# Diagonal and neighbour scores as element products summed by ones; own homes for the last four weight slabs

**Profile.** One profiled execution on the slowest core, in us unless ns is written; L12 is line 12 of the kernel. 1 busy time (PEld: TensorE's weight loads), 2 busy tenths in 40 slices (PEclk: granted clock), 3 DMA queues, 4 the chain that ended last, 5 costly groups with the idle time before them and its releaser, 6 DMA issues.

```text
span 301.6 us, 3864 instructions; the slowest of 8 cores (298.6 to 301.6 us)
## 1 busy us (share of the span) xinstructions
PE 294.5 (98%) x1538; PEld 251.0 (83%) x1538; DVE 199.7 (66%) x231; ACT 133.3 (44%) x159; POOL 1.3 (0%) x7
## 2 busy tenths in 40 slices
PE   8999999999999999999999999999999999999992
PEld 8788888888888888988888888888888888888861
DVE  0699879959997448466445767695566956523663
ACT  2998555231525525626545322433232450504563
POOL 0000000000000000001000000000000000000000
PEclk9999999999999999999999999999999999999999
DMA  6994473422056364384474322454451709440361
GB/s 134 314 312 158 163 190 103 137 73 72 0 127 206 101 195 141 108 230 143 148 234 130 125 76 72 136 193 69 154 147 62 202 9 239 166 154 2 90 189 70
DMA packets 12833, 42.00 MB, mean 139 GB/s; under 512 B 1552, under 2 KB 2832, under 8 KB 12816
## 3 DMA queue, kind: packets, MB, share of 16 engines
q1 hardware_dynamic: 12528, 41.24, 45.6%
q10 hardware_dynamic: 288, 0.52, 0.9%
HBM read 41.23 MB, written 0.52 MB: 138 GB/s over the span
## 4 chain that ended last, share of the span: by engine, by line
PE 91%; DMA 5%; ACT 1%; DVE 1%; issue 0%; SPq 0%; ACTq 0%
PE BW L870 29%; PE BZ L848 11%; PE BZ L892 7%; PE BY L1014 4%; PE BX L939 4%; PE BY L967 4%; PE BX L905 4%; PE BX L803 4%; PE BX L848 4%; PE BY L803 4%; PE BW L848 4%; PE BW L803 4%; PE BX L892 4%; DMA kT<-w_units 3%; DMA F_own<-w_first 2%; PE BY L957 2%
## 5 line engine op out<-in xcount | busy, mean ns | idle before, releaser
L530 DVE TENSOR_TENSOR w_lo<-w_raw,w_hi 128x1024 fp32r<-128x1024 f32 x52 | 63.2, 1223 | 49.5 <-ACT w_hi L356 48.4
L356 ACT ACTIVATE w_hi<-w_raw 128x1024 fp32r<-128x1024 f32 x52 | 55.1, 1060 | 43.1 <-DMA w_raw<-w_units 10.4
L870 PE MATMUL BW<-v_hi,h_hi 128*128 128x512 f32 x128 | 51.8, 405 | 0.0
L870 PE MATMUL BW<-v_lo,h_hi 128*128 128x512 f32 x128 | 50.0, 391 | 0.0
L870 PE MATMUL BW<-v_hi,h_lo 128*128 128x512 f32 x128 | 49.9, 390 | 0.0
L409 ACT ACTIVATE v_pre<-BW,rin 128x512 f32<-128x512 f32 x14 | 9.7, 691 | 61.2 <-PE BW L870 61.2
L870 PEld LDWEIGHTS BW<-v_lo,h_hi 128*128 128x128 f32 x128 | 24.0, 188 | 5.3
L870 PEld LDWEIGHTS BW<-v_hi,h_lo 128*128 128x128 f32 x128 | 24.1, 189 | 4.4
L870 PEld LDWEIGHTS BW<-v_hi,h_hi 128*128 128x128 f32 x128 | 24.1, 188 | 4.2
L390 ACT ACTIVATE FS<-FS 128x1024 f32<-128x1024 f32 x8 | 8.5, 1063 | 19.7 <-DVE FS L581 19.5
L591 DVE TENSOR_TENSOR_SCAN FS<-FS,zero 128x896 f32<-128x896 f32 x8 | 16.2, 2020 | 0.3
(11 more groups left out here) (193 smaller groups left out, 538.5 us busy)
## 6 DMA issues: line engine op xcount, KB each, us to landing
w_raw<-w_units SPq DMA_DIRECT2D x60, 512.0 KB, 4.7
rinB<-gains SPq DMA_DIRECT2D x3, 512.0 KB, 6.9
kT<-w_units SPq DMA_DIRECT2D x3, 512.0 KB, 8.9
w_raw<-w_first SPq DMA_DIRECT2D x7, 192.0 KB, 11.2
kT<-x_t SPq DMA_DIRECT2D x2, 512.0 KB, 9.2
v_own<-x_t SPq DMA_DIRECT2D x1, 512.0 KB, 11.8
S<-x_t SPq DMA_DIRECT2D x1, 512.0 KB, 11.0
Q<-x_t SPq DMA_DIRECT2D x1, 512.0 KB, 12.5
```

The source lines that it names most:

```text
L356: act.activation(split_target(unit, w_hi, v_hi), raw(n), ACT.Copy).then_inc(hi_ready, 1)
L530: dve.tensor_tensor(split_target(unit, w_lo, v_lo), raw(n), split_target(unit, w_hi, v_hi).bitcast(f32), ALU.subtract).then_inc(lo_ready, 1)
L870: mm = pe.matmul(BW[:, t % 2 * HALF:(t % 2 + 1) * HALF], x[:, k, tile], w[:, cols], start=(k == 0 and i == 0), stop=(k == KT - 1 and i == ...
```

**Timings so far.**

| | before |
|---|---|
| time, median of 3 (us) | 303.96 (303.73 to 304.43) |
| profiled execution, time / span of slowest core (us) | 303.36 / 301.6 |
| spans of cores 0 to 7 (us) | 298.6, 301.2, 299.6, 301.6, 300.0, 298.6, 301.1, 299.0 |
| TensorE / VectorE / ScalarE busy, share of the span | 98% / 66% / 44% |
| VectorE in 200 to 222 us: busy of 22.0 us | 14.45 |
| ScalarE `w_hi<-w_raw` 128x1024, one (us) | 1.06 |
| VectorE `w_lo<-w_raw,w_hi` 128x1024, one (us) | 1.22 |
| VectorE two-input product 128x512, one (us) | 0.68 |
| VectorE `K` from `F_own` (L663) ends; next `m_lo` (L658) runs (us, core 3) | 203.24; 204.43 to 205.12 |
| from the last transposes (`L1037`) to the last pair of output products (us): core 3 | 287.51 to 295.65 = 8.14 |
| the same, core 0 | 285.94 to 292.76 = 6.82 |

**Reference program.**

```python
h = rmsnorm(x, norm_g)
proj = einsum('btd,de->bte', h, w_in)          # pool_in, pool_gate, q, f_logit, i_in, rec_gate: 1024 columns each
y_pool = causal_multiscale_pool(pool_in, pool_w, pool_scale) * silu(pool_gate)
f = lb + (1 - lb) * sigmoid(f_logit)
# 8 heads of 128: k = 1 - f, v = i_in, q = silu(q)
S_t = diag(f_t) S_{t-1} + k_t v_t^T ;  o_t = S_t^T q_t
# inside a block: o_t = sum_s A[t,s] v_s,  A[t,s] = sum_d q[t,d] k[s,d] prod_{s<r<=t} f[r,d]
y_rec = rmsnorm_per_head(o) * rec_norm_g * silu(rec_gate)
out = rmsnorm(x + concat(y_pool, y_rec) @ w_out) * final_norm_g
```

**Modification.** The diagonal: VectorE forms K*Q for all eight heads (`KQ[0]`), ScalarE and VectorE split it into high and low parts (`kq_hi`, `kq_lo`, in the place that `y_hi`, `y_lo` take later), and TensorE multiplies a 128x128 matrix of ones in fp32r by them, 512 columns at a time; every row of `T1` then holds the sums over channels. The neighbours (`level(2)`) are done the same way from a product of 512 columns (`KQ[1]`). The product Q*F_own moves from behind level 1 to behind level 0. The last four slabs (`OUT[12:]`) leave the ring: the first is loaded into `FS[0]`, the others into column ranges of `kT`, each as soon as the states that read the range are done. At the start `rin`'s reciprocal is put ahead of one split.

```diff
--- before.py
+++ after.py
@@ -58,8 +58,8 @@
     + [("evac", 5), ("chain", 5), ("split", ("V", 1, 2)), ("F", 6, 0, 7), ("turn", 5), ("F", 6, 7, 8), ("evac", 6), ("chain", 6), ("split", ("V", 1, 3)),
        ("F", 7, 0, 7), ("turn", 6), ("F", 7, 7, 8),
        ("evac", 7), ("chain", 7), ("V", 1, 0, 0, 8)]
-    + own("pw", 0, 1) + [("pgain",), ("pwout",), ("V", 1, 1, 0, 2), ("turn", 7), ("keys",), ("V", 1, 1, 2, 8), ("tok", 4)]
-    + own("rg", 0, 1) + [("level", 0), ("state", 1, 1), ("V", 1, 2, 0, 4), ("level", 1), ("V", 1, 2, 4, 8), ("level", 2)]
+    + own("pw", 0, 1) + [("pgain",), ("pwout",), ("V", 1, 1, 0, 2), ("turn", 7), ("keys",), ("V", 1, 1, 2, 8), ("tok", 4), ("pairs", 0)]
+    + own("rg", 0, 1) + [("level", 0), ("state", 1, 1), ("V", 1, 2, 0, 4), ("level", 1), ("pairs", 1), ("V", 1, 2, 4, 8), ("level", 2)]
     + own("rg", 2, 3, 4) + [("state", 1, 2), ("tok", 5), ("V", 1, 3, 0, 4), ("level", 3), ("V", 1, 3, 4, 8)]
     + own("rg", 5) + [("level", 4)] + own("rg", 6, 7) + [("rgout",), ("state", 1, 3), ("V", 1, 4, 0, 4), ("level", 5), ("V", 1, 4, 4, 8)]
     + out(0, 1, 2) + [("state", 1, 4), ("level", 6), ("V", 1, 5, 0, 4), ("level", 7), ("V", 1, 5, 4, 8)]
@@ -105,8 +105,8 @@
 EARLY = [("F", 3), ("V", 0, 0), ("F", 4), ("V", 0, 1), ("V", 0, 2)]
 SPLITS = EARLY + [step[1] for step in STEPS if step[0] == "split"]
 SPLIT_AT = {unit: n for n, unit in enumerate(SPLITS)}
-LATE = SPLIT_AT[OUT[13]]
-assert SPLITS[LATE:] == OUT[13:]
+LATE = SPLIT_AT[OUT[12]]
+assert SPLITS[LATE:] == OUT[12:]
 
 
 def build_program(nc, x_t, x_own, w_first0, w_first, w_units, gains, ident_in, masks_in, rcount_in, out_ap):
@@ -158,6 +158,7 @@
         ident = sb("ident", [P, P])
         masks = sb("masks", [P, len(LEVELS), P // 2])
         rcount = sb("rcount", [P, len(WINDOWS), HALO])
+        ones_r = sb("ones_r", [P, P], f32r)
         eps = sb("eps", [P, 1])
         zero = sb("zero", [P, 1])
         lbm = sb("lbm", [P, HEADS])
@@ -185,6 +186,8 @@
         gain = rinB
         SIG = FS[2]
         y_hi, y_lo = (t[:, :, P:2 * P] for t in (h_hi, h_lo))
+        kq_hi, kq_lo = y_hi, y_lo
+        KQ = (FS[1][:], FS[0][:, 0:HALF])
         ones = region[:, 0:P]
 
         kT_flat = kT[:].rearrange("p a n -> p (a n)")
@@ -204,7 +207,7 @@
         x_half_loaded = sem("x_half_loaded")
         first_loaded = [sem(f"first_loaded{k}") for k in range(KT)]
         w_loaded = [sem(f"w_loaded{i}") for i in range(RAW)]
-        late_loaded = [sem(f"late_loaded{i}") for i in range(3)]
+        late_loaded = [sem(f"late_loaded{i}") for i in range(4)]
         gain_loaded = sem("gain_loaded")
         xres_loaded = sem("xres_loaded")
         out_stored = [sem(f"out_stored{h}") for h in range(2)]
@@ -223,6 +226,7 @@
         rgate_step, rgate_ready = sem("rgate_step"), sem("rgate_ready")
         tok_turned, tok_hi, tok_lo = sem("tok_turned"), sem("tok_hi"), sem("tok_lo")
         hb_step, sum_ready, mean_ready, d_ready, dhi_ready, dlo_ready = sem("hb_step"), sem("sum_ready"), sem("mean_ready"), sem("d_ready"), sem("dhi_ready"), sem("dlo_ready")
+        onesr_ready, kq_ready, kq_high, kq_low = sem("onesr_ready"), sem("kq_ready"), sem("kq_high"), sem("kq_low")
         at_zero, k_ready, tree = sem("at_zero"), sem("k_ready"), sem("tree")
         lvl_done, at_ready = sem("lvl_done"), sem("at_ready")
         o_done, osq_ready, oss_ready, orms_ready = sem("o_done"), sem("osq_ready"), sem("oss_ready"), sem("orms_ready")
@@ -238,9 +242,15 @@
 
         def raw(n):
 
-            if n >= LATE:
-                return kT_flat[:, (n - LATE) * KT * P:(n - LATE + 1) * KT * P]
+            if n > LATE:
+                return kT[:, :, (n - LATE - 1) * 2 * P:(n - LATE) * 2 * P]
+            if n == LATE:
+                return FS[0][:]
             return w_raw[:, n % RAW * KT * P:(n % RAW + 1) * KT * P]
+
+        def like_raw(target, n):
+
+            return target.rearrange("p (h n) -> p h n", h=GROUP) if n > LATE else target
 
         def split_target(unit, ring, values):
 
@@ -271,6 +281,9 @@
         def pair_half(b, m, which):
             return b.rearrange("p (n two m) -> p n two m", two=2, m=m)[:, :, which, :]
 
+        def pair_slots(t, j):
+            return t[:, 0:KT if j == 0 else KT // 2, :]
+
         def pair_total(m, which):
             return TOT[m].rearrange("p (n two) -> p n two", two=2)[:, :, which:which + 1]
 
@@ -278,6 +291,10 @@
 
         @block.sync
         def _(sp):
+            def load_late(i):
+                home, source = raw(LATE + i), w_units[LATE + i]
+                sp.dma_start(home, source.rearrange("p (h n) -> p h n", h=GROUP) if i else source).then_inc(late_loaded[i], 16)
+
             def load_gain(j):
                 sp.dma_start(gain[:], gains[j].partition_broadcast(P)).then_inc(gain_loaded, 16)
 
@@ -291,7 +308,7 @@
                 if n < RAW:
                     sp.wait_ge(flo_ready, (3, 6, 8)[n])
                 elif n >= LATE:
-                    sp.wait_ge(s_done, 2 * PT)
+                    continue
                 else:
                     sp.wait_ge(hi_ready, n - RAW + 1)
                     sp.wait_ge(lo_ready, n - RAW + 1)
@@ -310,7 +327,14 @@
                 if unit == OUT[6]:
                     sp.wait_ge(tok_turned, 6)
                     sp.dma_start(tok[:], x_own).then_inc(xres_loaded, 16)
-                sp.dma_start(raw(n), w_units[n]).then_inc(late_loaded[n - LATE] if n >= LATE else w_loaded[n % RAW], 16)
+                sp.dma_start(raw(n), w_units[n]).then_inc(w_loaded[n % RAW], 16)
+                if unit == OUT[7]:
+                    sp.wait_ge(kq_low, 2)
+                    load_late(0)
+                if unit in (OUT[8], OUT[9], OUT[11]):
+                    late = {OUT[8]: 1, OUT[9]: 2, OUT[11]: 3}[unit]
+                    sp.wait_ge(s_done, PT + 2 * late)
+                    load_late(late)
             sp.wait_ge(fin_ready[1], 1)
             sp.dma_start(out_ap[:, HALF:D], og[:, HALF:D]).then_inc(out_stored[1], 16)
             for h in range(2):
@@ -353,11 +377,13 @@
                     act.wait_ge(v_done, TT)
                 elif unit[2]:
                     act.wait_ge(a_done, (3, 6, 8)[unit[2] - 1])
-                act.activation(split_target(unit, w_hi, v_hi), raw(n), ACT.Copy).then_inc(hi_ready, 1)
+                act.activation(like_raw(split_target(unit, w_hi, v_hi), n), raw(n), ACT.Copy).then_inc(hi_ready, 1)
 
             act.dma_start(X[0][:, 0:HALF], x_t[0][:, 0:HALF]).then_inc(x_half_loaded, 16)
             act.wait_ge(const_ready, 2)
             act.activation(frms[:, 0:1], zero[:, 0:1], ACT.Exp).then_inc(warm_done, 1)
+            act.wait_ge(ones_ready, 1)
+            act.activation(ones_r[:], ones, ACT.Copy).then_inc(onesr_ready, 1)
             first_high(0)
             high_x(0, 0)
             high_x(0, 1)
@@ -440,6 +466,11 @@
                 cols = slice(j % 2 * HALF, (j % 2 + 1) * HALF)
                 act.activation(Q[:, cols] if j < 2 else m_hi[:, cols], T1, ACT.Copy).then_inc(tok_hi, 1)
 
+            def pairs_high(j):
+                act.wait_ge(kq_ready, j + 1)
+                act.wait_ge(*((lvl_done, 1) if j else (v_done, TT + 2)))
+                act.activation(pair_slots(kq_hi, j), KQ[j].rearrange("p (k n) -> p k n", n=P), ACT.Copy).then_inc(kq_high, 1)
+
             def read(b):
                 cols = slice(b * HALF, (b + 1) * HALF)
                 act.wait_ge(o_done, b + 1)
@@ -474,6 +505,8 @@
                     values(args[0], args[1])
                 elif kind == "state":
                     state(args[0], args[1])
+                elif kind == "pairs":
+                    pairs_high(args[0])
                 elif kind == "diff":
                     high_diff(args[0])
                 elif kind == "qout":
@@ -527,7 +560,7 @@
             def split(unit):
                 n = SPLIT_AT[unit]
                 dve.wait_ge(hi_ready, n + 1)
-                dve.tensor_tensor(split_target(unit, w_lo, v_lo), raw(n), split_target(unit, w_hi, v_hi).bitcast(f32),
+                dve.tensor_tensor(like_raw(split_target(unit, w_lo, v_lo), n), raw(n), like_raw(split_target(unit, w_hi, v_hi), n).bitcast(f32),
                                   ALU.subtract).then_inc(lo_ready, 1)
 
             dve.memset(ones, 1.0).then_inc(ones_ready, 1)
@@ -559,9 +592,9 @@
             split(EARLY[2])
             dve.wait_ge(sq_turned, 1)
             dve.tensor_reduce(ss[:], BZ[:].rearrange("p (c n) -> p c n", n=P), AX.X, ALU.add).then_inc(ss_ready, 1)
-            split(EARLY[3])
             dve.wait_ge(rms_ready, 1)
             dve.reciprocal(rin[:], rms[:]).then_inc(rin_ready, 1)
+            split(EARLY[3])
             split(EARLY[4])
             dve.wait_ge(lb_step, 7)
 
@@ -661,6 +694,23 @@
                 dve.wait_ge(f_step, f_steps[0])
                 dve.wait_ge(at_zero, 1)
                 dve.tensor_scalar(K, F_own[:], -1.0, 1.0, ALU.mult, ALU.add).then_inc(k_ready, 1)
+                dve.wait_ge(k_ready, 1)
```

(36 more changed lines are left out.)

**After the run.** The kernel now needs 0.74% less time.

| | before | after |
|---|---|---|
| time, median (us) | 303.90 (303.73 to 304.43, 4 runs) | 301.62 (301.50 to 302.09, 4 runs) |
| ratio of the times, 95% interval | | 0.9926 (0.9910 to 0.9941) |
| profiled execution, time / span of slowest core (us) | 303.36 / 301.6 (core 3) | 301.57 / 299.7 (core 7) |

The account below looks back on a forecast made before the run. TensorE, busy for 98% of the span, was taken to bound the kernel. From 303.96 us, 1.5 us at the levels and 1.1 us in the tail were subtracted, giving 301.4 us, range 300.2 to 302.8.

Parts of the forecast that it names:

- The levels' sum: Two diagonals and one neighbour level: 3.48 us replaced by 1.41 us, less a wait; net about 1.5 us on every core.
- a wait at the first diagonal: TensorE arrives at 206.0, the low part of K*Q ends near 206.85: about 0.6 us of the levels' gain given back.
- The tail: From last transposes to last products, earlier slab loads bring core 3 from 8.14 us near core 0's 6.82: say 1.1 us.
- that the other cores would limit the second gain little: Other cores, spanning 298.6 to 301.2 us, limit the tail's 1.1 us little, as all gain the 1.5 us.
- The reciprocal: Moving the reciprocal at the start is worth nothing, since TensorE does not wait there.
- The way to a slower kernel: Between 203 and 214 us TensorE waits for VectorE's added 3.8 us, tail gives nothing: 305.7 us; slower by over 0.2%: 0.05.

Follow-up runs that it names:

- the last set of runs: On another chip, the kernel before, the whole change, and the whole change with the first diagonal moved behind the state step: 321.1, 321.6 and 320.3 us.

**Why the prediction was right in its time and wrong in one step.**

The prediction said 301.4 us (300.2 to 302.8), and 301.62 us came. It was a sum of two gains, 1.5 us at the levels on every core and 1.1 us in the tail of the slowest.

**What carries the measured outcome: the products with ones.** Before, three of TensorE's steps, the two diagonals and the neighbours, took 0.89, 0.81 and 1.70 us as plain fp32 products, of which only a diagonal or a band was kept. As fp32r products of ones with 512 columns they take 1.02, 0.46 and 0.45 us. TensorE is the bound (98% busy), so the time of all cores falls: the stretch from the last pooling product to the first transposes of y went from 79.5 to 77.8 us on all eight cores. With the new levels alone and the old weight homes it was 77.8 us again on the four cores at full clock; with the new homes alone it stayed at 79.5 us. That is 1.7 us of the 2.3.

**The levels' sum.** The forecast took 3.48 us away, put 1.41 us in and gave 0.6 us back to a wait at the first diagonal, net 1.5 us; it came out at 1.7. The wait was there, by the mechanism forecast: K*Q, its high part and its low part follow each other on VectorE and ScalarE, and the low part was ready at 206.77 (forecast 206.85), while TensorE arrived at 206.14 (forecast 206.0). The wait itself was 0.45 us, and the product behind it held TensorE 0.34 us instead of 0.23; so the first diagonal took 1.02 us where the second took 0.46, 0.56 us given back. With the diagonal moved behind the state step, which needs nothing of it, TensorE waited no longer and the stretch fell by another 0.6 us on the two cores at full clock. Two terms were off. Both diagonals had been priced at 0.89 us; the second took 0.81, so 3.40 us went and not 3.48. And a smaller gain had been left out: after a plain fp32 step the next fp32r product holds TensorE 0.31 us instead of 0.22 (211.56 to 211.87 before; 211.26 to 211.48 after), and two such changes of type are gone. The sum with the measured steps: 1.02 + 0.46 + 0.45 - 0.89 - 0.81 - 1.70 = -1.47 us, and two times 0.09 us for the changes of type, -1.65 us.

**The tail.** Forecast: core 3 comes from 8.14 us near core 0's 6.82. It came to 6.82 (285.73 to 292.55): 1.3 us gained where 1.1 were forecast. Cores 1, 4 and 6 gained 0.7 to 1.1 us, and the other four, where nothing had come late, nothing. With the new levels and the old homes one of the two cores at full clock had a long tail again (7.8 us, the other 6.7); with the old levels and the new homes all five at full clock had 6.7 us. So it is the homes that do it. The mechanism has two parts, both named in the forecast. On core 3 of the kernel before, the slab `OUT[12]` came through the ring 1.07 us late; its split stood on VectorE ahead of the low part of y, and TensorE lost 0.6 us at that place. The slabs that were loaded into `kT` together, the last step of the chain a load of 8.90 us, came late as well, and TensorE lost another 0.7 us to them.

**The step that failed: that the other cores would limit the second gain little.** The metric takes the slowest core. By the forecast's own numbers core 1 (301.2 us), if it gained only the 1.5 us, would have stood at 299.7 us and held the gain of the slowest core to 1.9 us instead of 2.6. What came in its place: core 1 had late slabs too and went to 298.2 us, and core 3 fell by 3.1 us (301.6 to 298.5), more than forecast. But core 7 had a tail of 6.7 us before and nothing to gain in it; it lost 1.6 us to a granted clock of 0.81 between 15 and 26 us, and its first product came 0.6 us later than before. At 299.7 us it is the slowest, 1.2 us behind core 3. The span of the slowest core fell by 1.9 us, not by 2.6. The forecast came near since core 3's larger gain and core 7's loss work against each other; that part is luck.

**Whose is the low clock?** Not that of the change's start edits (a copy of ones and the reciprocal ahead of a split): with the start of the kernel before, in another set of runs, cores 6 and 7 showed 0.82 and 0.83 between 14 and 24 us and took 35.2 us for a stretch of 33.1. In that set the kernel before had a median clock of 0.97 on these two cores, and the whole change with the old start 0.97 too. On a chip with lower clocks it was 0.91 before and 0.90 with the whole change, and there the time did not fall (321.1 and 321.6 us), though the cores with nearly full clock gained 3 us. In the run after, cores 6 and 7 had 0.81 in a window from 15 to 26 us, neither the 2.4 GHz level (1.00) nor the 1.2 GHz level (0.50), and TensorE had been busy without a gap from 7 to 14 us. The Trainium skill, "TensorE: Matmul & The Clock Gate", section "Seeing it yourself", states a third level, 13/16 of the clock (0.81), set by a limit on peak current that takes a whole die. The 0.81 agrees with the figure, the whole die doesn't: cores 4 and 5 of that die had 1.00 in this window. Here the measurement decides. Why the profiled run of the kernel before had no such stretch on any core, and all four runs of the kernel after a mean of 0.987 to 0.992 on cores 6 and 7, stays open: the traces of before and after may not come from the same chip.

**The reciprocal.** Forecast at nothing; the two edits at the start alone, in the kernel before, changed the time by a ratio of 1.0004 (0.9966 to 1.0042), and on cores at full clock the stretch to the transposes of `rin` was 33.0 to 33.2 us with and without them.

**The way to a slower kernel** didn't come: VectorE's added 3.5 us fit into idle time (VectorE is busy for 68% of the span), as TensorE waits at one place of the levels only, for 0.45 us.

**What to carry to other kernels.**

Where only the diagonal of a product is wanted and TensorE is the bound, form the element product on an idle vector engine and sum it by ones, but give the chain product, high part, low part a step of TensorE's that doesn't need it to hide behind: here 0.6 us of a 2.3 us gain were lost for want of it. When the metric is the slowest core, write the forecast as a row per core: a gain that only late cores get ends at the next core in line. For a gain of 0.5% compare stretches of the same core at the same granted clock; the times of whole runs gave a ratio of 0.9985 with an interval from 0.9942 to 1.0027, while the stretches agreed to 0.1 us.

**What the runs showed of the hardware.**

- The granted clock differed by core and by chip: in the whole change with the start of before, cores 6 and 7 had a mean of 0.82 between 14 and 24 us while core 0 stayed at 1.00; in the last set of runs, on another chip, cores 6 and 7 had a mean of 0.90 to 0.91 and cores 0 and 1 0.994 to 0.998 in the same run. The kernel before took 303.9, 307.6 and 321.1 us in the three sets.
- Cores with neighbouring numbers had the lower clock together, not always the whole die. After the change cores 6 and 7 had 0.81 from 15 to 26 us and cores 4 and 5 1.00. With the new homes alone cores 2 and 3 had 0.81 from 84 to 97 us, and all of cores 4 to 7 0.81 from 94 to 106 us with cores 0 and 1 at 1.00; TensorE was busy throughout in each of these windows, and the clock came back to 1.00 while it stayed busy.
- A product of 512 columns in fp32r held TensorE 0.22 or 0.23 us, but 0.31 us right behind a plain fp32 step, and 0.34 us when it had waited for its input.
- Loads of 512 KB in pieces of 1 KB, issued one at a time and early, landed after 5.8 us in the median; three issued together at the end in pieces of 4 KB after 8.9 us. How much of this comes from the size of the pieces and how much from the other loads beside them wasn't separated.
